# The inverse root of the row statistics: on GpSimd as a power, or on ScalarE and VectorE

### What is the reference?

```python
def rms_norm(x, g):
    x32 = x.astype(jnp.float32)
    y = x32 * lax.rsqrt(jnp.mean(x32 * x32, axis=-1, keepdims=True) + RMS_EPS)
    return (y * g.astype(jnp.float32)).astype(x.dtype)
...
    r = r + rms_norm(mixed, norm_mix_post)
    r = r + 0.5 * rms_norm(swiglu_ffn(rms_norm(r, norm_ffn2_pre), w_ffn2_gate_up, w_ffn2_down), norm_ffn2_post)
    gate = jax.nn.sigmoid(rms_norm(r, norm_ple_pre) @ w_ple_gate)
    r = r + rms_norm(gate * (p @ w_ple_proj), norm_ple_post)
```

### What does the change do?

From transition s = 0 on, the sum of squares of the rows is finished on VectorE (`sum_rows`), and GpSimd raises it to the power -0.5, in place of ScalarE's Sqrt and VectorE's reciprocal. For the input's norm GpSimd also does the scaling and adds EPS. Two loads of the Sqrt table (`load_roots`) go; the Sigmoid table is loaded by a dummy activation behind `operand(1)`. Where `sum_rows` stands, ahead of the last `gain_rows`, is also where GpSimd is released. The norms before the first transition keep root and reciprocal.

```diff
+                nc.gpsimd.memset(minus_half[:], -0.5)
...
+                def invert_rows(s):
+
+                    pool.wait_ge(post_summed, 2 * s + 2 if s < 2 else 4 + len(GATES))
+                    nc.gpsimd.tensor_tensor(col(Y_INV), col(Y_SUM + len(pieces(s)) - 1), minus_half[0:NB], ALU.pow).then_inc(post_inverted, 1)
+
+                def invert_input(s):
+                    pool.wait_ge(pre_squared, s + 2)
+                    nc.gpsimd.tensor_scalar(col(R_ROOT), col(R_SQ), 1.0 / D, EPS, ALU.mult, ALU.add).then_inc(pre_rooted, 1)
+                    pool.wait_ge(pre_rooted, s + 2)
+                    nc.gpsimd.tensor_tensor(col(R_INV), col(R_ROOT), minus_half[0:NB], ALU.pow).then_inc(pre_inverted, 1)
+
+                invert_rows(0)
+                invert_input(0)
+                invert_rows(1)
+                invert_input(1)
+                invert_rows(2)
...
             @block.scalar
...
-                def root_rows(s):
-
-                    f = 4.0 if s == 1 else 1.0
-                    last = len(pieces(s)) - 1
-                    act.wait_ge(post_squared, 2 * s + last + 1)
-                    act.wait_ge(post_summed, s + last)
-                    nc.scalar.activation(col(Y_ROOT), col(Y_SQ + last), ACT.Sqrt, bias=col(Y_SUM + last - 1), scale=f / D).then_inc(post_rooted, 1)
-
...
-                    root_rows(s)
                     split_half(ahead, 1)
...
                     nc.scalar.activation(flat, r[:], ACT.Square, accum_out=col(R_SQ)).then_inc(pre_squared, 1)
-                    act.wait_ge(pre_squared, s + 2)
-                    nc.scalar.activation(col(R_ROOT), col(R_SQ), ACT.Sqrt, bias=eps[0:NB, 0:1], scale=1.0 / D).then_inc(pre_rooted, 1)
...
                     if (kind, j) == ("d", PAIRS - 2):
                         hidden2_high(PAIRS - 1)
-                        load_roots()
...
                 operand(1, G_PLE, {2: (GATE + 2,), KD - 1: (GATE + 3,)})
+                nc.scalar.activation(warm[:], eps[:, 0:1], ACT.Sigmoid).then_inc(warmed, 1)
...
-                    if i == len(GATES) - 1:
-                        load_roots()
                     act.wait_ge(z_made, i + 1)
                     square_piece(2, i)
-                root_rows(2)
...
             @block.vector
...
-                def invert_rows(s):
-
-                    dve.wait_ge(post_rooted, s + 1)
-                    nc.vector.reciprocal(col(Y_INV), col(Y_ROOT)).then_inc(post_inverted, 1)
+                def sum_rows(s):
+
+                    sum_piece(s, len(pieces(s)) - 1)
+
+                def residual(first, size, s):
+
                     dve.wait_ge(post_inverted, s + 1)
...
                 gain_rows(0, 0)
                 split(FFN2 + 1)
+                sum_rows(0)
                 gain_rows(0, 1)
-                invert_rows(0)
                 operand(0, G_PRE2)
                 split(FFN2 + 2)
-                invert_input(0)
                 split(FFN2 + LO_AHEAD)
...
                 split_half(GATE + 1, 0)
+                sum_rows(1)
                 gain_rows(1, 1)
-                invert_rows(1)
                 operand(1, G_PLE)
...
                 split(GATE + 3)
-                invert_input(1)
...
+                sum_rows(2)
                 gain_rows(2, i)
-                invert_rows(2)
```

More of the change, by code:

```diff
@@ L148, in encoder_layer @@
         ones, ident = sb("ones", [P, P]), sb("ident_sb", [P, P])
-        eps, warm = sb("eps", [P, 2]), sb("warm", [P, 1])
+        eps, warm, minus_half = sb("eps", [P, 2]), sb("warm", [P, 1]), sb("minus_half", [P, 1])
         gT = sb("gT_sb", [P, NG])
@@ L204, in encoder_layer @@
             sem(n) for n in ("p_turned", "p_act", "conv_made", "attn_made", "m_squared", "m_rooted"))
-        m_turned, op_hi_made, post_squared, post_summed, post_rooted, rows_done = (
-            sem(n) for n in ("m_turned", "op_hi_made", "post_squared", "post_summed", "post_rooted", "rows_done"))
+        m_turned, op_hi_made, post_squared, post_summed, rows_done = (
+            sem(n) for n in ("m_turned", "op_hi_made", "post_squared", "post_summed", "rows_done"))
         r2_turned, h2_turned, h2_hi_made, silu2_made, p_in, p_hi_made = (
@@ L241, in pieces @@
             return [(first, size, z[:, first:first + size]) for first, size, _ in GATES]
-        (M_SQ, M_ROOT, M_INV, R_SQ, R_ROOT, R_INV, Y_SQ, Y_SUM, Y_ROOT, Y_INV) = (0, 2, 4, 6, 7, 8, 9, 12, 14, 15)
+        (M_SQ, M_ROOT, M_INV, R_SQ, R_ROOT, R_INV, Y_SQ, Y_SUM, Y_INV) = (0, 2, 4, 6, 7, 8, 9, 12, 15)
         def col(c):
@@ L772, in sum_piece @@
                     dve.wait_ge(post_squared, 2 * s + i + 1)
+                    if s and i == 0:
+                        dve.wait_ge(post_inverted, s)
                     if i == 0:
@@ L775, in sum_piece @@
                     else:
-                        dve.wait_ge(post_summed, s + i)
+                        dve.wait_ge(post_summed, 2 * s + i)
                         nc.vector.scalar_tensor_tensor(col(Y_SUM + i), col(Y_SQ + i), f / D, col(Y_SUM + i - 1),
                                                        ALU.mult, ALU.add).then_inc(post_summed, 1)
-                def invert_rows(s):
-                    dve.wait_ge(post_rooted, s + 1)
-                    nc.vector.reciprocal(col(Y_INV), col(Y_ROOT)).then_inc(post_inverted, 1)
+                def sum_rows(s):
+                    sum_piece(s, len(pieces(s)) - 1)
+                def residual(first, size, s):
                     dve.wait_ge(post_inverted, s + 1)
-                def residual(first, size):
                     part = r[:, first:first + size]
@@ L801, in residual_piece @@
                         dve.wait_ge(post_gained, 2 * s + 1 + i // 2)
-                        residual(first * P, (last - first) * P)
+                        residual(first * P, (last - first) * P, s)
                     residual_piece(0)
@@ L815, in operand @@
                         low(kk)
-                def invert_input(s):
-                    dve.wait_ge(pre_rooted, s + 2)
-                    nc.vector.reciprocal(col(R_INV), col(R_ROOT)).then_inc(pre_inverted, 1)
                 dve.wait_ge(g_nat_in, 16)
@@ L874, in _ @@
                         sum_piece(2, i)
+                sum_rows(2)
                 gain_rows(2, i)
-                invert_rows(2)
                 for i, (first, size, _) in enumerate(GATES):
                     dve.wait_ge(post_gained, 4 + i + 1)
-                    residual(first, size)
+                    residual(first, size, 2)
             @block.tensor
```

### What does the profiler show before the change?

How to read it: one execution, slowest core, us unless ns; L and a number is a source line. 1 busy time by engine, 2 the same in 40 slices (tenths; PEclk the granted TensorE clock), 3 DMA queues, 4 the chain that set the end, 5 groups by cost and what they waited for, 6 DMA issues and landing times.

```text
span 364.3 us, 4978 instructions; the slowest of 8 cores (359.3 to 364.3 us)
## 1 busy us (share of the span) xinstructions
PE 339.9 (93%) x1960; PEld 289.9 (80%) x1960; DVE 289.7 (80%) x327; ACT 242.7 (67%) x322; POOL 41.1 (11%) x67
## 2 busy tenths in 40 slices
PE   8599999999999999998599999979999999999992
PEld 7599999999999999998586667746677777775671
DVE  0669899999999773543979989676999999888784
ACT  3556876666666755543578696658977777777874
POOL 2323332222222100000400010000000000000000
PEclk9699999999999999999699999889999999999997
DMA  6999998766666578475037994997999999999301
GB/s 130 368 307 308 331 302 288 255 233 230 232 230 232 180 286 303 156 270 193 0 117 197 374 350 156 312 311 274 304 307 330 334 355 353 340 344 365 147 0 43
DMA packets 14651, 92.40 MB, mean 254 GB/s; under 512 B 1888, under 2 KB 3234, under 8 KB 3908
## 3 DMA queue, kind: packets, MB, share of 16 engines
q1 hardware_dynamic: 14400, 90.70, 73.2%
q10 hardware_dynamic: 228, 1.38, 1.5%
HBM read 91.16 MB, written 0.92 MB: 253 GB/s over the span
## 4 chain that ended last, share of the span: by engine, by line
PE 81%; DVE 8%; ACT 5%; DMA 3%; issue 2%; SPq 0%; DVEq 0%; ACTq 0%
PE bank L922 18%; PE bank L901 11%; PE bank L931 11%; PE bank L895 11%; PE bank L902 11%; PE bank L903 11%; PE bank L897 5%; DMA raw<-w 3%; PE bank L889 3%; DVE wlo L580 2%; ACT whi L331 2%; PE bank L884 1%; DVE wlo L590 1%; PE bank L992 1%; DVE r L789 1%
## 5 line engine op out<-in xcount | busy, mean ns | idle before, releaser
L580 DVE TENSOR_TENSOR wlo<-raw,whi 128x2048 fp32r<-128x2048 f32 x81 | 193.0, 2389 | 6.5 <-ACT whi L331 4.1
L331 ACT ACTIVATE whi<-raw 128x2048 fp32r<-128x2048 f32 x81 | 154.2, 1912 | 27.5 <-PE bank L903 11.2
L922 PE MATMUL bank<-xs,whi 128*128 128x384 f32 x352 | 67.7, 346 | 4.5 <-ACT whi L364 4.5
L922 PEld LDWEIGHTS bank<-xs,whi 128*128 128x128 f32 x352 | 62.3, 195 | 4.7 <-ACT whi L364 4.7
L901 PE MATMUL bank<-whi,xs 128*96 128x512 f32 (+1 forms) x160 | 63.7, 398 | 1.1 <-DVE xs L796 0.6
L903 PE MATMUL bank<-wlo,xs 128*96 128x512 f32 (+1 forms) x160 | 62.4, 390 | 0.0
L902 PE MATMUL bank<-whi,xs 128*96 128x512 f32 (+1 forms) x160 | 62.2, 389 | 0.0
L895 PE MATMUL bank<-hs,whi 128*128 128x384 f32 x176 | 51.9, 365 | 0.0
L897 PE MATMUL bank<-hs,wlo 128*128 128x192 f32 x176 | 44.4, 252 | 0.0
L931 PE MATMUL bank<-xs,wlo 128*128 128x192 f32 x352 | 42.5, 273 | 0.0
L931 PEld LDWEIGHTS bank<-xs,wlo 128*128 128x128 f32 x352 | 42.3, 192 | 0.0
(11 more groups left out here) (141 smaller groups left out, 358.9 us busy)
## 6 DMA issues: line engine op xcount, KB each, us to landing
raw<-w SPq DMA_DIRECT2D x83, 1024.0 KB, 9.0
g_nat_sb<-g_nat ACTq DMA_DIRECT2D x1, 1152.0 KB, 9.4
raw<-w SPq DMA_DIRECT2D x2, 512.0 KB, 10.5
xT_sb<-xT SPq DMA_DIRECT2D x1, 768.0 KB, 6.3
conv_w_sb<-conv_w SPq DMA_DIRECT2D x1, 576.0 KB
cin<-cin_sb ACTq DMA_DIRECT2D x1, 192.0 KB, 6.4
y<-r SPq DMA_DIRECT2D x1, 192.0 KB, 2.1
y<-r SPq DMA_DIRECT2D x2, 96.0 KB, 2.1
```

What stands on the lines that cost most here:

```text
L331: nc.scalar.activation(whi[:, c % SPLIT], raw_of(c), ACT.Copy).then_inc(hi_made, 1)
L580: nc.vector.tensor_tensor(wlo[:, c % SPLIT], raw_of(c), whi[:, c % SPLIT].bitcast(F32), ALU.subtract).then_inc(lo_made, 1)
L922: nc.tensor.matmul(bank[:, f % 2 * 2 + part, 0:2 * N1], hi(f, (part * KD + k) * P, P), xs[:, k].rearrange("p a t -> p (a t)"), start=(k == ...
```

### How fast was the old version?

| | |
|---|---|
| time, median of 3 runs | 366.77 us (365.03 to 384.64) |
| the profiled execution, its time | 366.04 us |
| the same, span of its slowest core | 364.3 us (cores 359.3 to 364.3) |
| TensorE busy | 339.9 us (93%) |
| VectorE busy | 289.7 us (80%) |
| ScalarE busy | 242.7 us (67%) |
| GpSimd busy | 41.1 us (11%), its last work at 210.65 us |
| chain that ended last | PE 81%, DVE 8%, ACT 5%, DMA 3% |

### What was predicted before the run?

TensorE, busy 93% of the span, was taken as the bound. The end gains 0.9 + 0.6 - 0.2 = 1.3 us; with TensorE's 0.41 us wait closed, the sum is -1.7 us: 365.1 us, range 363.2 to 367.5.

### What happened to the run time?

The edit cost 0.59% of the run time.

| | before | changed |
|---|---|---|
| time, median of 20 runs | 366.76 us | 369.16 us |
| ratio, with 95% interval | 1 | 1.0059 (1.0038 to 1.0080) |
| the profiled execution, its time | 366.04 us | 367.31 us |
| the same, span of its slowest core | 364.3 us | 365.5 us |
| TensorE busy | 339.9 us | 339.5 us |

The changed kernel is slower by 0.59%, that is 2.2 us (1.4 to 2.9). The profiled executions are single ones, and the one of the changed kernel lies 1.9 us under its median. Most of them agree over the cores of a run to 0.03 us; where cores of an experiment's profile ran at a disturbed clock, its stages are from the others (four cores of tt_add, hold_split and input_back, seven of tile_only).

A forecast was written before the change was run, and what follows sets the result against it.

The forecast's parts named there:

- The dropped load and dummy root: At the end, dropping the 1.28 us table load and 0.20 us dummy root starts the last square about 0.9 us earlier.
- The power was estimated at 0.5 us: One-column power on GpSimd: 0.19 us extrapolated from two products, plus the arithmetic, estimated at 0.5 us.
- the new sum and power: At the end, root (0.30) and reciprocal (0.15) become VectorE's sum (0.15) and GpSimd's power (0.5): 0.2 us lost.
- The first sigmoid no longer waits for a split: At the end, its 0.55 us wait for a reciprocal behind VectorE's split goes on GpSimd, gaining about 0.6 us.
- TensorE's wait of 0.41 us closes: First transition: VectorE no longer holds a split back for the reciprocal, which should close TensorE's 0.41 us wait for hidden rows.
- the power is hidden beside a gain product: In both row norms the power runs beside a gain product of 0.68 us, so it costs nothing.
- Nothing else changes: Not written in the prediction; its sum had no term for the declaration of a new tile.
- The strongest way to the other side: A software power of about 2 us outlasts both gain products by 1.4 us each and loses at the end: +2.7 us, 369.5 us.

The follow-up runs named there:

- tt_add: Changed kernel, new tile kept, GpSimd's input-norm scaling replaced by an add of EPS, division by D moved into ScalarE's Square; ratio to before 1.0104 (1.0067 to 1.0141).
- hold_split: Changed kernel, exponent in a free column, VectorE's split held until the input norm's power; no ratio, first row-sum operation to end 124.6 us, against 124.1 before.
- input_back: Changed kernel, exponent in a free column, input norms back on root and reciprocal; first row-sum operation to end 123.9 us, before 124.1; one whole execution 365.41 us.
- tile_only: Kernel before, with only the new 4-byte tile and its memset added, no norm changed; ratio 1.0065 (1.0036 to 1.0094).

### Why was the prediction wrong?

Forecast was a gain of 1.7 us, to 365.1 us; measured was a loss of 2.2 us by the ratio, with a median of 369.16 us against 366.76. The loss has two causes of about the same size, 1.5 us each, and neither was a term of the sum. The step of the prediction that failed is the one that had the input norm on GpSimd wait for no split of VectorE.

**The first cause: GpSimd's scaling of the input norm ran beside a split of VectorE and was held up until that ended.** It took 1.88 us in the first transition and 2.05 us in the second, where the same instruction with no split beside it took 0.19 us, and also took 0.19 us when VectorE was made to hold the split back. An add of another kind in its place took the same 1.88 and 2.05 us. The changed kernel lost 0.9 us in the first transition by it (from the input's sum of squares to the second hidden rows 12.29 us, before 11.39) and 0.6 us in the second (to the first sigmoid 2.80 us, before 2.19). With the input norms put back to root and reciprocal both fell to 11.39 and 2.20 us. The Trainium skill, "SBUF — State Buffer", section "Who interferes with whom", says that a VectorE instruction with two SBUF inputs contends with a GpSimd instruction that reads SBUF, that the ports they share are an exclusive lock, and that the order of issue decides who blocks. The trace agrees: the split reads `raw` and `whi`, started 0.3 to 0.5 us ahead, and the scaling ended 0.05 us behind it on all eight cores in both transitions.

**The second cause: the new tile of 4 bytes moved the tiles behind it, and TensorE's matmuls came at longer intervals.** Added alone to the kernel before, the tile made it slower by 0.65% (0.36 to 0.94%). The intervals of 1,040 matmuls of the first FFN summed to 149.36 us against 148.28, at a granted clock of 1.00 in both from 55 to 110 us, and the second FFN took another 0.35 us more. With the exponent in a free column of an existing tile, the changed kernel took 1.0033 (1.0013 to 1.0053) times the kernel before, instead of 1.0059 (1.0038 to 1.0080), and the intervals were back at 148.31 us. The two ratios overlap, and the tile alone cost as much by its ratio as the whole change. So the price of the tile, 1.4 us, rests on the stages and not on the ratios. Why the new addresses cost time stays open.

The stages add up. Against the kernel before: moved tiles +1.1 and +0.4, the input norms +0.9 and +0.6, the three residuals 0.1 + 0.1 + 0.5 later, the dropped load and root at the end -1.0; together +2.7 us, inside the interval of 1.4 to 2.9. The stretch between the first FFN and the first transition, which no run was made for, took 67.5 us against 68.2 before, and the cores of the kernel before reach from 66.9 to 68.5.

The steps of the prediction, one by one:

- *The dropped load and dummy root bring the last square 0.9 us earlier.* Right: the stage from the first sigmoid to the last sum of squares went from 5.92 to 4.88 us.
- *The power was estimated at 0.5 us.* Right: 0.55 us, in part by luck, as it was extrapolated from two products with a guess for the arithmetic.
- *At the end the new sum and power cost 0.2 us more than root and reciprocal.* Mis-sized: from the last sum to the residual 1.05 us, before 0.56, so 0.5 us. The last power took 0.66 us and the sum on VectorE ahead of it 0.16 us; the rest is the handovers between engines.
- *The first sigmoid no longer waits for a split, since on GpSimd its inverse stands behind nothing: 0.6 us gained.* This is the step that failed. GpSimd's own list was empty, but the operation waited for the split all the same, in another way: 0.6 us lost. The forecast would have held for GpSimd alone: with the split held back the sigmoid started 0.8 us earlier than before.
- *In the first transition TensorE's wait of 0.41 us closes.* Failed in the same way: it became 0.94 us. VectorE's split ended 0.8 us earlier, 1.9 us behind the input's sum in place of 2.7, but the silu was later by 0.9 us.
- *In both row norms the power is hidden beside a gain product.* Nearly right: the residuals came 0.1 us later each. That product reads one operand from PSUM, and the power beside it took its 0.55 us.
- *Nothing else changes.* Not said, but assumed: the declaration of a tile had no term in the sum, and it cost 1.4 us.

The strongest way to the other side was given as a power of 2 us. It was a 2 us operation on GpSimd in the path, but another one, and by waiting rather than by arithmetic.

### What carries over to other kernels?

Before work goes to GpSimd, look at what VectorE runs at that very time: beside a VectorE split with both operands in SBUF, a GpSimd operation on one column waited for all that was left of it, 1.7 to 1.9 us here, and the empty list of GpSimd says nothing about that. A new tile moves the tiles declared behind it: here a constant in a free column of an existing tile avoided the loss, and a change that adds a tile should be timed against the old kernel with that tile alone. The gain from dropping a table load off the last chain was real, 1.0 us, but half of it went to the handovers that replaced the root and reciprocal.

### What did the runs show of the hardware that was not expected?

- A 4-byte tile that nothing in the computation reads made 128x384 matmuls go from a median of 336 ns to 338 ns, and the first FFN's 1,040 intervals 0.7% longer, in all four kernels with the tile; in all three with the exponent in the free column they stayed as before. Both halves of the weights (`whi`, `wlo`) are declared ahead of the new tile and stay where they were. `xs` and `hs` are declared behind it. The extra 1.1 us lies in the intervals of the matmuls that read `xs`, 102.2 us before; those that read `hs` sum to 46.1 us with the tile and without. So the address of `xs` is the likely one, but no run moved it alone, and which addresses are good was not tried.
- A power of one column on GpSimd costs 0.55 us, a scaling of one column 0.19 us. Beside a split a scaling or an add took whatever was left of the split: 1.88 us where it started 0.46 us behind the split's start and 2.05 us where it started 0.28 us behind, equal to 0.03 us over the cores.
- The last power, which started 0.16 us behind a gain product with both operands in SBUF, took 0.66 us, and the four beside no such product 0.55 us. That this is the same wait is likely from the order of starts, but no run took it apart.
